# Turned copies of a score group before the next group's chain, and more weight splits before the turned copies of the last products

### What is the reference?

```python
z = jnp.einsum('bsd,de->bse', h, w_in)          # q_a k_a v_a lr_a gate_a | q_b k_b v_b gate_b | m_a m_b
o_a = gla_mixer(q_a, k_a, v_a, log_a)           # 4 heads, chunks of 64, recurrent state
y_a = (rmsnorm(o_a, g_gla_out) * silu(gate_a)) @ w_out_gla
z_ts = q_b[t] . k_b[s] / sqrt(128)              # stick-breaking scores, 8 heads, keys s < t
w_ts = exp(log_sigmoid(z_ts) + sum of log_sigmoid(-z_tj) over s < j < t)
y_b = ((w @ v_b) * silu(gate_b)) @ w_out_sb
x = x + (sigmoid(m_a) * y_a + sigmoid(m_b) * y_b) @ w_out
u = rmsnorm(x, g_ple)
x = x + sigmoid(u @ w_ple_gate) * (p @ w_ple)
return rmsnorm(x, g_final)
```

### What was edited?

In the scores, ACT and DVE take the turned copies of group i - 2 ahead of the chain of group i (on DVE after its zn) for i = 2 to 7; DVE's splits of gb and of the value slice move between zn and the scan, one round later. In the last products, DVE splits mb7 and ob0 before the turned copies of obT; ACT splits og2 and DVE og0 and og1 before onT; ACT splits up to wo2 and DVE up to wo0 before the first half of mT; ACT up to wo7 and DVE up to wo4 before the second; DVE up to pg4 before the second half of uT. No instruction is added or removed; the orders of PE, POOL and SP are the same.

```diff
--- before.py
+++ after.py
@@ -1310,7 +1310,14 @@
                 for m in range(m0, m1):
                     copy(scores_of(ATh, m), scores_of(AT, m)).then_inc(at_high, 1)
 
+            def take_weights(i):
+                g = GROUPS[i]
+                for r, (j0, n) in enumerate(w_rounds(g)):
+                    high_turn(("w", g, r), WT[:, g, j0:j0 + n, HI, :])
+
             for i in range(NB + 2):
+                if 2 <= i < NB:
+                    take_weights(i - 2)
                 if i < NB:
                     g = GROUPS[i]
                     a = T1[g][:, 0:(g + 1) * P]
@@ -1327,10 +1334,8 @@
                     s.activation(T2[g][:, 0:(g + 1) * P], T2[g][:, 0:(g + 1) * P], ACT.Exp).then_inc(z_w, 1)
                 if i == NB:
                     high_scores(NB // 4, NB // 2)
-                if i >= 2:
-                    g = GROUPS[i - 2]
-                    for r, (j0, n) in enumerate(w_rounds(g)):
-                        high_turn(("w", g, r), WT[:, g, j0:j0 + n, HI, :])
+                if i >= NB:
+                    take_weights(i - 2)
                 if i == NB - 1:
                     high_scores(0, NB // 4)
                 if i == NB:
@@ -1390,12 +1395,12 @@
             high_turn("pT", pT[:, HI, :, :])
             high_parts(*POST[12])
             take_gate("mb")
-            high_parts("og", 1)
+            high_parts("og", 2)
             high_turns("onT", onT)
             s.preload_act_table_set(EXP_LN)
-            high_parts(*POST[24])
+            high_parts(*POST[26])
             high_turn(("mT", 0), mT[:, HI, 0:4, :])
-            high_parts(*POST[29])
+            high_parts(*POST[31])
             high_turn(("mT", 1), mT[:, HI, 4:8, :])
             high_parts(*POST[33])
 
@@ -1680,21 +1685,22 @@
 
                     is_full(dve, ("z", g))
                     frees(v.tensor_tensor(zn[g][:, :], z, norm[:, 0:w], ALU.mult), ("z", g))
-                    dve.wait_ge(z_relu, i + 1)
-                    dve.wait_ge(z_ln, i + 1)
-                    v.tensor_tensor_scan(y[:, ::-1], a[:, ::-1], y[:, ::-1], 0.0, ALU.add, ALU.add).then_inc(cum, 1)
-                    dve.wait_ge(cum, i + 1)
-                    v.tensor_tensor(y, zn[g][:, :], y, ALU.subtract).then_inc(z_sum, 1)
                 if i >= 2:
                     e = GROUPS[i - 2]
                     for r, (j0, n) in enumerate(w_rounds(e)):
                         low_turn(("w", e, r), WT[:, e, j0:j0 + n, LO, :], WT[:, e, j0:j0 + n, HI, :])
                 if i >= 2 and e % 4 == 2:
                     v.memset(WT[:, e, e + 1, :, :].bitcast(F32), 0.0)
-                if i < HIGHS:
-                    low_pieces("gb", i)
-                if i == 1:
+                if 1 <= i <= HIGHS:
+                    low_pieces("gb", i - 1)
+                if i == 2:
                     low_slice(0)
+                if i < NB:
+                    dve.wait_ge(z_relu, i + 1)
+                    dve.wait_ge(z_ln, i + 1)
+                    v.tensor_tensor_scan(y[:, ::-1], a[:, ::-1], y[:, ::-1], 0.0, ALU.add, ALU.add).then_inc(cum, 1)
+                    dve.wait_ge(cum, i + 1)
+                    v.tensor_tensor(y, zn[g][:, :], y, ALU.subtract).then_inc(z_sum, 1)
                 if i == NB - 1:
                     for m in range(NB // 2):
                         dve.wait_ge(at_high, m + 1)
@@ -1738,10 +1744,8 @@
             is_full(dve, "o_b")
             for c in range(2):
                 frees(v.tensor_tensor(half(obg, c), half(at("o_b"), c), half(gb_s, c), ALU.mult), "o_b")
-            low_pieces("mb", 6)
+            low_pieces("ob", 0)
             low_turns("obT", obT)
-            low_pieces("mb", 7)
-            low_pieces("ob", 0)
             low_turn("pT", pT[:, LO, :, :], pT[:, HI, :, :])
             low_pieces("ob", 2)
 
@@ -1754,23 +1758,22 @@
             is_taken(dve, "o_a")
             dve.wait_ge(ga_done, 1)
             v.tensor_tensor(on[:, :], on[:, :], ga_s[:, :], ALU.mult).then_inc(on_ready, 1)
-            low_pieces("ob", KD - 1)
+            low_pieces("og", 1)
             low_turns("onT", onT)
 
             is_taken(dve, "ma")
             is_taken(dve, "mb")
-            low_pieces("og", 1)
             for c in range(2):
                 is_full(dve, ("ob", c))
                 frees(v.tensor_tensor(half(mtmp, c), half(at(("ob", c)), c), half(mb_s, c), ALU.mult), ("ob", c))
             for c in range(2):
-                low_pieces(*(("og", 4), ("wo", 0))[c])
+                low_pieces(*(("og", 4), ("wo", 1))[c])
                 is_full(dve, ("og", c))
                 frees(v.tensor_tensor(half(mrg, c), half(at(("og", c)), c), half(ma_s, c), ALU.mult), ("og", c))
                 is_taken(dve, ("ob", c))
                 is_taken(dve, ("og", c))
                 v.tensor_tensor(half(mrg, c), half(mrg, c), half(mtmp, c), ALU.add).then_inc(merged, 1)
-                low_pieces(*(("og", 6), ("wo", 2))[c])
+                low_pieces(*(("wo", 0), ("wo", 4))[c])
                 low_turn(("mT", c), mT[:, LO, 4 * c:4 * c + 4, :], mT[:, HI, 4 * c:4 * c + 4, :])
             dve.wait_ge(xo2_in, 16)
             def sum_half(c):
@@ -1782,7 +1785,7 @@
             low_pieces("pg", 0)
             sum_half(1)
             low_turn(("uT", 0), uT[:, LO, 0:4, :], uT[:, HI, 0:4, :])
-            low_pieces("pg", 2)
+            low_pieces("pg", 4)
             low_turn(("uT", 1), uT[:, LO, 4:8, :], uT[:, HI, 4:8, :])
             low_pieces(*POST[-1])
```

### What did one profiled run look like?

The page is one execution under the profiler, slowest core; times in us unless marked ns, Lnnn a source line. Parts: engine busy times, 40 slices in busy tenths (PEclk is TensorE's granted clock), DMA queues, the critical chain, the costliest instruction groups (busy, mean ns, idle before and its releaser), DMA issues.

```text
span 425.8 us, 6346 instructions; the slowest of 8 cores (422.6 to 425.8 us)
## 1 busy us (share of the span) xinstructions
PE 390.2 (92%) x2146; PEld 335.9 (79%) x2146; DVE 254.3 (60%) x375; ACT 239.5 (56%) x358; POOL 23.8 (6%) x19
## 2 busy tenths in 40 slices
PE   0899999999999899987999999999999998977981
PEld 0567889888999788966988989989999986755771
DVE  2897568599554415566555383513325279877984
ACT  2899777486464325665665173321224598646674
POOL 2100300000000010000102010100110000000000
PEclk9988998999998999989999889999999988999997
DMA  7992044043728700010226582830458799998301
GB/s 192 315 335 100 0 117 180 3 138 138 269 99 251 269 27 2 0 52 0 100 99 196 164 302 82 260 114 35 148 154 284 241 308 346 317 318 273 132 1 50
DMA packets 19273, 68.19 MB, mean 160 GB/s; under 512 B 2137, under 2 KB 2777, under 8 KB 19242
## 3 DMA queue, kind: packets, MB, share of 16 engines
q1 hardware_dynamic: 18720, 67.30, 48.2%
q10 hardware_dynamic: 522, 0.50, 0.5%
HBM read 67.27 MB, written 0.52 MB: 159 GB/s over the span
## 4 chain that ended last, share of the span: by engine, by line
PE 69%; ACT 10%; DVE 9%; issue 7%; DMA 3%; ACTq 0%; DVEq 0%; SPq 0%
PE psT L956 13%; PE psC L679 8%; PE psT L967 7%; PE psB L758 6%; PE psA L758 6%; PE psB L702 5%; ACT HIGH L1074 4%; DVE LOW L608 3%; PE psB L977 3%; PE psA L926 3%; PE psA L988 3%; DMA xt<-in_x_t 2%; PE psC L888 2%; PE psT L739 2%; PE psT L796 2%
## 5 line engine op out<-in xcount | busy, mean ns | idle before, releaser
L608 DVE TENSOR_TENSOR LOW<-RAW,HIGH 128x1024 fp32r<-128x1024 f32 x74 | 87.8, 1222 | 15.2 <-ACT HIGH L1074 15.1
L1074 ACT ACTIVATE HIGH<-RAW 128x1024 fp32r<-128x1024 f32 x74 | 74.8, 1052 | 8.6 <-DMA RAW<-in_tiles 8.4
L956 PE MATMUL psT<-WT,hnh 128*128 128x512 f32 (+1 forms) x192 | 50.7, 351 | 0.0
L956 PEld LDWEIGHTS psT<-WT,hnh 128*128 128x128 f32 x192 | 34.7, 192 | 4.5
L1465 DVE TENSOR_TENSOR ahl<-psT,ahh 128x512 fp32r<-128x512 f32 x8 | 5.5, 692 | 49.4 <-ACT ahh L1074 49.4
L956 PE MATMUL psT<-WT,hnl 128*128 128x512 f32 (+1 forms) x96 | 33.7, 351 | 0.0
L926 PE MATMUL psA<-HT,QP 128*128 128x512 f32 (+1 forms) x144 | 30.9, 370 | 0.7 <-DVE QP L1465 0.7
L643 POOL TENSOR_TENSOR hnf<-hnf,small 128x1024 f32<-128x1024 f32 x8 | 16.1, 2013 | 249.8 <-DMA hnf<-in_x_slices 249.8
L679 PE MATMUL psC<-HIGH,hTo 128*128 128x512 f32 x96 | 30.0, 413 | 0.0
L926 PEld LDWEIGHTS psA<-HT,QP 128*128 128x128 f32 x144 | 24.8, 196 | 5.0 <-issue 1.1
L926 PE MATMUL psB<-HT,QP 128*128 128x384 f32 (+2 forms) x144 | 25.5, 330 | 0.0
(11 more groups left out here) (228 smaller groups left out, 887.3 us busy)
## 6 DMA issues: line engine op xcount, KB each, us to landing
RAW<-in_tiles SPq DMA_DIRECT2D x106, 512.0 KB, 7.4
xt<-in_x_t SPq DMA_DIRECT2D x8, 512.0 KB, 13.2
hnf<-in_x_slices SPq DMA_DIRECT2D x8, 512.0 KB, 5.1
xo<-in_x_own SPq DMA_DIRECT2D x2, 512.0 KB, 12.5
xot<-in_x_own_t SPq DMA_DIRECT2D x1, 512.0 KB, 18.0
ggla<-in_g_gla_out SPq DMA_DIRECT2D x1, 512.0 KB, 3.6
gfin<-in_g_final SPq DMA_DIRECT2D x1, 512.0 KB, 6.4
out_rows<-res SPq DMA_DIRECT2D x1, 320.0 KB, 2.3
```

Source lines behind the costliest of these rows:

```text
L608: ins_of(LOW[raw_slot[n]][:, :], raw(n)[:, :], HIGH[high_slot[n]][:, :].bitcast(F32), ALU.subtract).then_inc(w_low, 1)
L956: mm = t.matmul(at((name, k))[:, (g - 4 * half) * P:BANK], h_, WT[:, g:4 * half + 4, j, b, :], start=j == 0 and (a, b) == PASSES[0], stop= ...
L1074: return s.activation(out_, in_, ACT.Copy, scale=scale)
```

### How long did it take before?

| what | us |
| --- | --- |
| median of 3 runs (424.3 to 424.52) | 424.36 |
| the profiled execution, its own time | 427.46 |
| span of its slowest core, 2 | 425.8 |
| spans of the others | 422.6 to 424.9 |
| PE busy on core 2 | 390.2 |
| DVE busy, ACT busy | 254.3, 239.5 |

### Did it help?

Run time went down by 3.9%.

The changed kernel took 407.97 us (median of 4 runs, 407.56 to 408.42), the kernel before on the same chip 424.36 (median of 3, 424.3 to 424.52). Now and then the cores of a die get a lower clock and an execution takes some per cent longer; such executions, here one of 463.04 us of the kernel before, stay out of the ratios. The ratio is 0.9612, with a 95% interval of 0.9586 to 0.9637: 16.5 us less.

The account below looks back on a forecast made before the run. PE was taken as the bound, busy 390.2 of 425.8 us, with waits ending at DVE. Scores 6.5 plus last products 7.0 make 13.5 us off the 424.36 median: 410.9 us, range 407.8 to 417.0.

Parts of the forecast that it names:

- the term of 6.5 us: Scores: two PE waits for turned banks (4.46 us), 0.3 of restarts and 1.7 of low clock go.
- upper bound of 6.7: Scores: the most the gain could be, with the clock's part at 1.9 us; the least was 4.5.
- the margins for the Exp: Scores: each Exp on ACT is ready 0.5 to 2.4 us before PE wants it.
- The 1.7 for the clock: Scores, group 3's product: the stretch at clock 0.50 after the first wait goes, 1.7 us.
- obT, put at nothing: Last products: mb7 and ob0 split earlier, but DVE then waits for pT's turning, so no gain.
- the wait at ob3: Last products: PE's wait of about 1.5 us behind the making of `on` stays.
- 7.0 us forecast: Last products: waits fall from 9.8 to 4.0 us, a gain of 5.8, and five fewer restarts give 1.2.
- the places named: Last products: about four PE waits left: near ob3, near og5, at uT's first turning; about 4 us in all.
- The loads, put at nothing: Last products: loads come no faster with the DMA share full, and pieces are split well after landing; 0 us.
- Late copies: Rival, last products: four copies each end one DVE split late, 4.5 us return, 415.4 us; chance 0.18.
- the slower outcome: Rival: ten splits on DVE ahead of turned copies are all paid by PE, 429.6 us; chance 0.02.
- One more stretch at 0.81: Rival: PE with fewer pauses gets another 15.1 us stretch at low clock, costing 2.9 us, 413.8 us; chance 0.10.

Follow-up runs that it names:

- e4: Changed kernel with DVE's splits of gb and of the value slice left behind the difference, copies still first on both engines: 417.51 us, ratio 0.9868 to the kernel before.
- e9: The kernel before, unchanged, profiled once more: 423.82 us.
- e5: Changed kernel without its edit around obT (mb7 and ob0 split after the copies again): 407.82 us, ratio 0.9621 to the kernel before.
- e6: Changed kernel without ACT's part in the last products, DVE's new order kept: 407.57 us, ratio 0.961 to the kernel before.
- e8: Changed kernel with ob1 split before obT's copies, ob3 before `on`, og5 before mrg, x1's first half before ple1's split: 403.70 us, ratio 0.9529 to the kernel before.
- e10: Changed kernel with wo1 and wo2 also split on DVE before mT's first half: og and wo 29.98 us against 28.94; no whole time compared.
- e3: Kernel before with only ACT taking its turned copies first in the scores, DVE's order as before: 425.05 us, ratio 1.0033.

### Why the prediction came out as it did

**The scores: right in mechanism, the term of 6.5 us too small; measured 8.4,** above its own upper bound of 6.7. PE did wait for a bank behind a copy that was queued, the margins for the Exp held, and e4 shows that they are what would give way next. But the sum was read from one core, whose first wait was followed by a stretch at 0.50; that slower product took up the wait of 1.68 that other cores have ahead of group 5's turning. On core 1 in e9 the waits are 2.13 + 1.68 + 2.34 = 6.15 us, not 4.46, and with 1.7 for the low clock behind the third wait and three restarts of 0.24 they make 8.6, where the stage shows 8.4. Core 2 of the execution shown had 66.56 us by the same measure, 7.0 more than the change, so on the core that I read the term was nearly right; it was the choice of one core that undersized it. The 1.7 for the clock was right there in a way not meant: cores 0 and 6 of the same execution have no stretch at 0.50 and all three waits, and their 66.7 and 66.6 us are no longer and no shorter. Behind the first wait the low clock stands in the place of the second wait and costs nothing of its own; the change takes away both.

**obT, put at nothing: this step missed.** It was said that everything from there on stays where it was. The stage is 0.7 us shorter, and e5 shows the wait and its return. The row that would have told it was covered by an execution at 0.81.

**ob: the wait at ob3 was said to stay at about 1.5.** It stays, at 2.0 (2.1 in the kernel before at full clock). By cores the stage of ob has two lengths: 14.6 and 16.2 us before (e9), 14.5 and 15.7 after, the longer where a stretch at 0.50 follows ob3. Like for like that is 0.1 or 0.5 us, and the 0.5 is where the low stretch fell; only the 0.1 can be the order's.

**og, wo and pg: 7.0 us forecast, 7.0 measured** (2.29 + 3.09 + 1.65), stage by stage, and the waits left are 4.2 us against 4.0, at the places named. No copy of onT, mT or uT is waited for. e6 adds that this was all DVE's: ACT's edits, which the prediction treated as one with them, do nothing.

**The loads, put at nothing: right.** All later splits came earlier and none waited for a load; in e8 PE runs another 4.3 us faster with the DMA share at 1.01.

**The rivals.** Late copies did not come, but e10 shows the mechanism and its point: two splits more on the first half of mT, and it costs 1.7 us at wo0. For the slower outcome that would have to happen at many places at once; it happened at none. One more stretch at 0.81 did not come either, nor were there any. The argument against it was weak: the 0.98 of the 131.8 us of slices is a mean, with one stretch of 15.1 us at 0.81 in it, from 237.7 on. The forecast kept the old ones out of the sum only by taking the difference off the median, and that step held, since the same kernel had none in e9. The Trainium skill ("TensorE: Matmul & The Clock Gate", Seeing it yourself) has the dense load of three cores of a die bring the 13/16 clock within some 20 us and keep it. The trace disagrees where the chip was undisturbed: all eight cores run the 131.8 us of slices at 1.00, before (e9) and after. It agrees in part for cores 0 to 3 in e10, whose clock was 0.81 for most of 24 to 184 us; but in the slices behind that they ran at 1.00. What puts a die in the one case or the other no run here tells.

### What carries over to other kernels?

When PE waits for a bank, look at what stands in the queue ahead of the copy that frees it, on the engine that comes last: moving that copy, and what must then not be in its way, was worth 8.4 us, and moving it on the other engine alone nothing (e3). Read a wait on several cores and in a second execution before pricing it: a low clock on the core shown took the place of a wait of 1.7 us in one place and of 0.5 in another. Splits can be put ahead of a copy as long as the copy still ends before PE's product does; count that margin in splits, fill it, and stop there.

### What the chip showed that was not expected

The execution shown ahead of the prediction had, on core 2, five stretches of 15.1 us at a clock of 0.81, the one at 342.6 among them. The same kernel in e9 had none, and so it was for the changed one, so a single execution's 0.81 says nothing about an order of instructions.

A stretch of 3.4 us at 0.50 (1.2 GHz) follows the wait of 2.0 us at ob3 on cores 0, 1, 2, 5 and 7 of the changed kernel, but not on 3, 4 and 6. Windows of core 5, the wait in the first and the matmuls behind it in the second:

```profile
342.40:345.80 3.40, 1.38 (x7) 0.85 (x6) 3.23 (x4) 3.40 (x4) 0.00 (x0) 1.00 1.05 349
345.80:349.20 3.40, 3.40 (x10) 2.66 (x9) 3.40 (x4) 0.18 (x1) 0.00 (x0) 0.50 1.06 343
```

In the kernel before it came behind the first wait of the scores (2.11 us) or the third (2.34 us, e9), on cores 3 and 5 of e9 behind both. What it costs depends on what comes next: in ob 1.2 us (15.7 against 14.5, the change) and 1.6 (16.2 against 14.6, e9), behind the third wait of the scores 1.4 (68.0 against 66.6), and behind the first wait nothing, as the wait after it is shorter by as much. In e8, where the wait at ob3 is 0.7 us, no core has it. A wait of 2 us can thus be worth more than its length, and by how much differs from core to core.
